# Mixer projections of a streaming-encoder layer as three products of high and low float32r parts, with the low weight parts streamed from DRAM

**Profiler page.** The page is one execution under the profiler, slowest core; times in us unless marked ns, Lnnn a source line. Parts: engine busy times, 40 slices in busy tenths (PEclk is TensorE's granted clock), DMA queues, the critical chain, the costliest instruction groups (busy, mean ns, idle before and its releaser), DMA issues. The chain is left out here.

```text
span 2132.3 us, 30927 instructions
## 1 busy us (share of the span) xinstructions
PE 1996.5 (94%) x11014; PEld 1521.0 (71%) x11015; DVE 888.3 (42%) x2437; ACT 536.6 (25%) x987; POOL 268.3 (13%) x394
## 2 busy tenths in 40 slices
PE   7999999999999999999999689995799999999990
PEld 6776777677867776677767568884777777777770
DVE  0555455545554555455544643335222122121223
ACT  1432233223322332233232622220011111111113
POOL 3000000000000000000000310001122222222225
PEclk9999999999999999999999889997699999999995
DMA  8000000000000000000000334435499987777748
GB/s 309 11 21 20 1 21 21 21 1 20 21 21 1 21 21 21 1 21 21 21 1 11 128 112 157 155 150 236 120 330 304 335 276 248 245 251 245 228 98 325
DMA packets 62221, 243.45 MB, mean 114 GB/s; under 512 B 9946, under 2 KB 12068, under 8 KB 49844
## 3 DMA queue, kind: packets, MB, share of 16 engines
q1 hardware_dynamic: 47732, 189.66, 23.5%
q0 software_dynamic: 14400, 52.44, 10.2%
HBM read 181.26 MB, written 60.82 MB: 114 GB/s over the span
## 5 line engine op out<-in xcount | busy, mean ns | idle before, releaser
L581 PE MATMUL bank<-region,xnT 128*128 128x512 f32 (+1 forms) x1360 | 514.1, 530 | 0.0
L581 PEld LDWEIGHTS bank<-region,xnT 128*128 128x128 f32 x1360 | 231.8, 190 | 225.7 <-issue 221.0
L574 PEld LDWEIGHTS bank<-xnT,region 128*128 128x128 f32 x3264 | 380.4, 196 | 13.7 <-issue 7.7
L574 PE MATMUL bank<-xnT,region 128*128 128x128 f32 x3264 | 383.6, 280 | 3.2 <-DMA region<-w_in 3.2
L1569 PE MATMUL bank<-region 128*128 x1536 | 342.7, 382 | 5.5 <-DVE region L1709 5.5
L1569 PEld LDWEIGHTS bank<-region 128*128 128x128 f32 x1536 | 293.9, 191 | 66.2 <-issue 28.1
L1593 PE MATMUL bank<-region,hidT 128*128 x376 | 173.6, 604 | 0.0
L976 DVE COPY_PREDICATED aT<-lmask,bank 128x128 f32<-128x128 uint8 (+1 forms) x256 | 75.4, 355 | 186.1 <-PE bank L729 182.8
L1717 DVE TENSOR_TENSOR hid<-silu_gate,bank 128x256 f32<-128x256 f32 x48 | 20.2, 421 | 313.2 <-ACT silu_gate L1497 313.2
L1593 PEld LDWEIGHTS bank<-region,hidT 128*128 128x128 f32 x376 | 67.6, 189 | 70.7 <-issue 67.5
L876 DVE SCALAR_TENSOR_TENSOR conv_acc<-conv_in,vec,conv_acc 128x128 f32<-128x128 f32 x408 | 111.6, 347 | 1.2
(11 more groups left out here) (279 smaller groups left out, 2482.1 us busy)
## 6 DMA issues: line engine op xcount, KB each, us to landing
region<-w_gate SPq DMA_DIRECT2D x32, 1024.0 KB, 5.0
region<-w_up SPq DMA_DIRECT2D x32, 1024.0 KB, 7.3
region<-w_down SPq DMA_DIRECT2D x32, 1024.0 KB, 12.0
region<-w_in SPq DMA_DIRECT2D x7, 2048.0 KB, 17.9
yT_dram<-conv_tanh SPq DMA_DIRECT2D x17, 512.0 KB, 2.9
x_in<-x SPq DMA_DIRECT2D x16, 512.0 KB, 3.8
yT<-yT_dram SPq DMA_DIRECT2D x16, 512.0 KB, 4.8
h<-x SPq DMA_DIRECT2D x16, 512.0 KB, 3.2
```

What stands on the lines that cost most here:

```text
L574: mm = nc.tensor.matmul(dst[:, i * P:(i + 1) * P], w_in[:, k, col + i * P:col + (i + 1) * P], xnT[:, k, :], start=(k == 0), stop=(k == KT ...
L581: mm = nc.tensor.matmul(dst, xnT[:, k, :], w_in[:, k, col:col + width], start=(k == 0), stop=(k == KT - 1))
```

**Starting point.**

- time, median of 3 runs: 2136.23 us (2134.17 to 2137.5)
- time of the profiled execution: 2134.14 us, span 2132.3 us
- TensorE busy: 1996.5 us (94%)
- VectorE, ScalarE, GpSimd busy: 888.3, 536.6, 268.3 us
- projections in `channels` (L574), TensorE: 383.6 us, 3264 records
- projections in `tokens` (L581), TensorE: 514.1 us, 1360 records
- moved by DMA: 243.45 MB, mean 114 GB/s

**Computes.**

```python
def hybrid_mixer(xn, w_in, ...):                       # xn = rmsnorm(h, norm1_g)
    z = (xn @ w_in).astype(F32)                        # (2064 x 1024) @ (1024 x 3608)
    qk_m, v_m, o_m, ig, fg, q_g, k_g, v_g, gate_g, code_g = jnp.split(z, ...)
    # widths    1024, 512, 512, 4, 4, 256, 256, 512, 512, 16
    qk_m = silu(causal_depthwise_conv(qk_m, conv_w, conv_b)); q_m, k_m = jnp.split(qk_m, 2, axis=-1)
    h_m = mlstm_heads(q_m, k_m, v_m, ig + gate_b[0], log_sigmoid(fg + gate_b[1]))
    y_m = head_rmsnorm(h_m, m_norm_g) * sigmoid(o_m)
    la = log_sigmoid(code_g @ a_w2 + a_b) / G_TAU
    y_g = head_rmsnorm(gla_heads(q_g, k_g, v_g, la), g_norm_g) * silu(gate_g)
    return concatenate([y_m, y_g]) @ w_out
h = h + hybrid_mixer(rmsnorm(h, norm1_g), ...)
h = h + hierarchical_moe(rmsnorm(h, norm2_g), ...)     # then a final rmsnorm
```

**Change tried.** Every group of 512 columns of the projection is computed token-major as `x_hi @ w_hi + x_hi @ w_lo + x_lo @ w_hi`, where hi is the float32r rounding and lo the rest. The norm gain is folded into the weights, and the tokens' scale is applied when ScalarE reads the product out of PSUM. Groups q, k and GLA q/k are then transposed by TensorE (four transposes of 128x128 each). At the start ScalarE and VectorE split `w_in` in 28 pieces of 512 KB; the high parts stay in SBUF except two pieces, and 30 entries of 512 KB are written to a DRAM tensor and read again in each chunk through a ring of 5 slots. `conv_in`, `v_aug`, `vg`, `gate2` and `misc` become single buffers, the order of v and o is exchanged, and x is transposed before it is normalised.

```diff
+G_Q, G_QKG, G_O, G_V_, G_VG, G_GG = 1, 2, 3, 4, 5, 6
+W_COLUMNS = [C_QK + M_WIDTH, C_QK, C_QG, C_O, C_V, C_VG, C_GG]
+W = 512
+QUARTERS = [2, 3, 0, 1]
+QUARTER = 2 * W
+def lo_entry(g, pos):
+    return 4 * g + pos if g < G_GG else [25, 27, 28, 29][pos]
+def hi_entry(g, pos):
+    return [24, 26][pos] if g == G_GG and pos < 2 else None
+ENTRIES, RING_W = 30, 5
+PER_SLOT = ENTRIES // RING_W
+STAGES = 4
+PIECES = 4 * len(W_COLUMNS)
+HI_WORDS = 6 * KT * W + 4 * W
+REGION = HI_WORDS + RING_W * QUARTER + 2 * KT * MISC
...
+            def load_raw(s):
+                g, pos = divmod(s, 4)
+                k = 2 * QUARTERS[pos]
+                sp.dma_start(stage[s % STAGES].rearrange("p (k n) -> p k n", k=2),
+                             w_rows[:, k:k + 2, W_COLUMNS[g]:W_COLUMNS[g] + W]).then_inc(raw_loaded[s % STAGES], 16)
+            def store_split(s):
+                for e in (hi_entry(*divmod(s, 4)), lo_entry(*divmod(s, 4))):
+                    if e is not None:
+                        sp.dma_start(t["w_split"][e], ring[:, e % RING_W, :].bitcast(F32)).then_inc(ring_stored[e % RING_W], 16)
+            def load_split(m, e):
+                slot, i = e % RING_W, e // RING_W
+                sp.wait_ge(ring_used[slot], m * PER_SLOT + i)
+                sp.dma_start(ring[:, slot, :].bitcast(F32), t["w_split"][e]).then_inc(ring_loaded[slot], 16)
+            for s in range(STAGES):
+                load_raw(s)
...
+            for s in range(PIECES):
+                sp.wait_ge(lo_done, s + 1)
+                if s + STAGES < PIECES:
+                    load_raw(s + STAGES)
+                store_split(s)
+                if s == 3:
+                    sp.wait_ge(x_ss, 1)
+                    sp.dma_start(x_in[:, :], at(t["x"], 0)).then_inc(x_loaded, 16)
+            for slot in range(RING_W):
+                sp.wait_ge(ring_stored[slot], 16 * PER_SLOT)
+            for e in range(RING_W):
+                load_split(1, e)
...
+                def store_yT():
+                    sp.wait_ge(yT_out, c + 1)
+                    sp.dma_start(at(t["yT"], c), yT[:, :, :].rearrange("p a b -> p (a b)")).then_inc(yT_stored, 16)
+                if is_last(c):
+                    store_yT()
+                    return
+                two_on = not (isinstance(c, int) and c + 2 >= CHUNKS)
+                for e in range(ENTRIES):
+                    if e == 4 and two_on:
+                        sp.wait_ge(x_ss, c + 2)
+                        sp.dma_start(x_in[:, :], at(t["x"], c + 1)).then_inc(x_loaded, 16)
+                    if e == lo_entry(G_VG, 3) + 1:
+                        store_yT()
+                    if e + RING_W < ENTRIES:
+                        load_split(c + 1, e + RING_W)
+                    elif two_on:
+                        load_split(c + 2, e + RING_W - ENTRIES)
...
+            def x_high(m, half):
+                act.wait_ge(xT_ready, m + 1)
+                if half == 0:
+                    wait(act, gg_ready, m)
+                nc.scalar.activation(xhi[:, 4 * half:4 * half + 4, :],
+                                     bank[2 + half][:, :].rearrange("p (a b) -> p a b", a=4), ACT.Copy).then_inc(xhi_ready, 1)
+            def x_square(m):
+                act.wait_ge(xT_ready, m + 1)
+                wait(act, x_rs, m)
+                nc.scalar.activation(x_in[:, :], x_in[:, :], ACT.Square, scale=D_MODEL ** -0.5,
                                      accum_out=xss[:, :]).then_inc(x_ss, 1)
+            def split_hi(g):
+                for pos in range(4):
+                    s, e = 4 * g + pos, hi_entry(g, pos)
+                    act.wait_ge(raw_loaded[s % STAGES], 16 * (s // STAGES + 1))
+                    if e is not None:
+                        act.wait_ge(ring_stored[e % RING_W], 16 * (e // RING_W))
+                        act.wait_ge(ring_used[e % RING_W], e // RING_W)
+                    for i in range(2):
+                        k = 2 * QUARTERS[pos] + i
+                        w = nc.scalar.activation(hi_w(g, pos, i), stage[s % STAGES][:, i * W:(i + 1) * W], ACT.Copy,
+                                                 scale=vec[:, R_NORM1 + k:R_NORM1 + k + 1])
+                        if i == 0:
+                            link(w)
+                    w.then_inc(hi_done, 1)
...
+            def out_zk(m, par):
+                act.wait_ge(k_ready, m + 1)
                 act.wait_ge(x_rs, m + 1)
-                act.wait_ge(x_ss, m + 1)
-                nc.scalar.activation(xn[:, :], x_in[:, :], ACT.Copy, scale=xrs[:, :]).then_inc(xn_ready, 1)
-
-            def out_q(m, par):
+                nc.scalar.activation(z[:, :], bank[1][:, :], ACT.Copy, scale=xrs[par][:, :]).then_inc(zk_out, 1)
...
+            def out_k(m):
+                act.wait_ge(k_T, m + 1)
+                nc.scalar.activation(conv_in[:, 4:8, CONV_K - 1:], bank[1][:, :].rearrange("p (a b) -> p a b", a=4),
+                                     ACT.Copy).then_inc(k_out, 1)
...
-            def channels(dst, col, tiles, second_half=None):
-
-                for i in range(tiles):
-                    for k in range(KT):
-                        if second_half is not None and (i, k) == (0, KT // 2):
-                            pe.wait_ge(xnT_ready, second_half)
-                        mm = nc.tensor.matmul(dst[:, i * P:(i + 1) * P], w_in[:, k, col + i * P:col + (i + 1) * P],
-                                              xnT[:, k, :], start=(k == 0), stop=(k == KT - 1))
+            def project(m, g, dst, places=range(4)):
+                for pos in places:
+                    lo, hi = lo_entry(g, pos), hi_entry(g, pos)
+                    if isinstance(m, int) and m == 0:
+                        pe.wait_ge(lo_done, 4 * g + pos + 1)
+                    else:
+                        for e in (lo,) if hi is None else (hi, lo):
+                            pe.wait_ge(ring_loaded[e % RING_W], m * (16 * PER_SLOT) + 16 * (e // RING_W + 1 - PER_SLOT))
+                    if g == 0 and pos % 2 == 0:
+                        pe.wait_ge(xlo_ready, m * 2 + (1 + pos // 2))
+                    for i in range(2):
+                        k = 2 * QUARTERS[pos] + i
+                        first, last = (pos, i) == (0, 0), (pos, i) == (3, 1)
+                        if hi is None:
+                            nc.tensor.matmul(dst, xhi[:, k, :], hi_w(g, pos, i), start=first, stop=False)
+                            mm = nc.tensor.matmul(dst, xhi[:, k, :], lo_w(g, pos, i), start=False, stop=False)
+                            if i == 1:
+                                mm.then_inc(ring_used[lo % RING_W], 1)
+                            mm = nc.tensor.matmul(dst, xlo[:, k, :], hi_w(g, pos, i), start=False, stop=last)
+                        else:
+                            nc.tensor.matmul(dst, xlo[:, k, :], hi_w(g, pos, i), start=first, stop=False)
+                            mm = nc.tensor.matmul(dst, xhi[:, k, :], hi_w(g, pos, i), start=False, stop=False)
+                            if i == 1:
+                                mm.then_inc(ring_used[hi % RING_W], 1)
+                            mm = nc.tensor.matmul(dst, xhi[:, k, :], lo_w(g, pos, i), start=False, stop=False)
+                            if i == 1:
+                                mm.then_inc(ring_used[lo % RING_W], 1)
                 return mm
...
+            def z_T(b):
+                for i in range(4):
+                    mm = nc.tensor.transpose(bank[b][:, i * P:(i + 1) * P], z[:, i * P:(i + 1) * P], ident[:, :])
                 return mm
...
-                tokens(bank[4][:, 0:MISC], S_MISC, MISC).then_inc(misc_ready, 1)
+                dst = bank[4][:, 0:MISC]
+                for k in range(KT):
+                    nc.tensor.matmul(dst, xhi[:, k, :], misc_hi[:, k, :], start=(k == 0), stop=False)
+                    nc.tensor.matmul(dst, xhi[:, k, :], misc_lo[:, k, :], start=False, stop=False)
+                    mm = nc.tensor.matmul(dst, xlo[:, k, :], misc_hi[:, k, :], start=False, stop=(k == KT - 1))
+                mm.then_inc(misc_ready, 1)
...
-            for f in (p_q, p_k, p_qkg, p_v, p_o, p_misc, p_vg):
+            for f in (p_k, p_q, t_k, t_q, p_qkg, t_qkg, p_o, p_v, p_misc, p_vg):
                 f(0)
+            p_gg(0, x_T_between=True)
...
                 last, nxt = is_last(c), 1 - par
                 if not last:
                     p_k(c + 1)
                     p_q(c + 1)
+                    t_k(c + 1)
...
                                              ident[0:M_HEADS, 0:M_HEADS])
                 mm.then_inc(bc_ready, 1)
+                if not last:
+                    t_q(c + 1)
...
                     if g == 1 and not last:
-                        p_v(c + 1)
+                        t_qkg(c + 1)
+                        p_o(c + 1)
                 if level_groups(c):
                     pe.wait_ge(lvl_done, len(LEVEL_GROUPS) - 1)
                 else:
-                    p_v(c + 1)
```

(211 more changed lines are left out.)

129 lines of the change are left out of this document (56 added, 73 removed).

**Estimate beforehand.** The prediction took TensorE to bound the mixer: 16 chunks each about 7.8 us shorter save 125 us and the start loses 48 us, so 2136 - 125 + 48 gives about 2059 us, range 2020 to 2110.

**After the run.** The kernel now needs 2.2% more time.

The changed kernel takes 2182.03 us (median of 4 runs, 2180.18 to 2185.44), against 2136.86 us for the kernel before in the same series. The ratio is 1.0218, with a 95% interval of 1.0205 to 1.0231: it is slower by 2.2%. The profiled execution has a span of 2182.1 us, 49.8 us more than before.

The account below looks back on a forecast made before the run.

Parts of the forecast that it names:

- TensorE bounds the mixer, and a chunk is as long as its products: Mixer chunks: one follows the next after 71.1 us, filled almost wholly with TensorE matmuls; the change saves about 7.8 us each.
- A group of 512 columns costs 5.45 us: Mixer projections: 24 float32r products at 0.22 to 0.23 us each; seven groups fall from 50.4 to 38.2 us.
- Waits of 1 us for other engines per chunk, where cover is shorter: TensorE in each chunk: 1 us of waits allowed, as fewer products cover the chain behind the gate and work elsewhere.
- Waits of 1 us for the ring per chunk: GLA v to q groups: entries taken every 1.36 us but delivered every 1.6 us, so 1 us was allowed.
- The clock: TensorE's clock in the chunks: the prediction gave no term and no size for it.
- The small group, 1 us more: Small projection group in each chunk: eight more TensorE instructions, costing about 1 us.
- The start gives back 48 us: Kernel start: 30 MB pass the queue before the ring fills, about 100 us at 300 GB/s, losing 48 us.
- The 55 us for the first load: Start of the kernel before: it waits for 14.7 MB at 270 GB/s, 55 us.
- The strongest way to the other side: Ring transfers late throughout, chunks over 68.5 us, start 60 us longer: 2154 us, slower than before; chance 0.07.

**Why the prediction was wrong.**

**The main cause.** The kernel became slower (2182.0 against 2136.9 us) although TensorE has less to do, because the store of the output tile yT stood ahead of a ring refill in the program of the DMA queue. That program runs in order, so a refill whose slot was free waited for a store whose data came late. In the traced chunk the slot was free from about 657.5 us, but the queue issued nothing until the store went out at 660.9 us; the DMA engines were at a share of 0.04 and 0.14 in the two stretches of 2 us from 658 to 662 us, and TensorE stood from 661.7 to 666.2 us. That happened once in each chunk: 65 us of waits in 980 us. With the store moved four places down, the same bytes moved, the kernel took 2086.1 us, 96 us less than the changed kernel and 2.4% less than the kernel before.

**Step by step.**

- *TensorE bounds the mixer, and a chunk is as long as its products.* Right for the kernel before (busy 973 of 980 us). It was wrong to keep it as the only bound afterwards: in the changed kernel TensorE idles for 69 of 980 us.
- *A group of 512 columns costs 5.45 us.* Nearly right. The products stand 0.233 us apart and not 0.227, so a group takes 5.6 us, 1 us more per chunk in all. It is not the stream: with no ring traffic in the chunks the pace was 0.233 us too. What makes it slower than in the router phase (0.227) was not found. The Trainium skill, page "TensorE: Matmul & The Clock Gate", section "Back-to-back issue gap", gives a distance of N/2.4 + 2.5 ns, 216 ns for 512 columns, for the isolated gap, and about 131 ns for a sustained stream. The trace has 233 ns here, above both, and the measurement decides.
- *Waits of 1 us for other engines per chunk, where cover is shorter.* They did not come: the changed kernel has none that the kernel before had not (0.5 us per chunk for VectorE in both). Only without streaming did 0.3 us of them show.
- *Waits of 1 us for the ring per chunk.* This is the step that failed. The rates were compared (51 us of transfer in a chunk of 62), and the run of groups from GLA v to q was looked at, but only by rate. The order of the queue's program was not followed: what each issue waits for, and what stands behind it. The wait is 4.7 us per chunk. With the store moved it is 1.8 us, at a place where the DMA engines are full (share 1.03 at 417 GB/s from 626 to 636 us of that trace, where 325 GB/s were reckoned with). If that rest is the rate's, which was not tested, the 1 us allowed for it was near.
- *The clock.* The prediction had no term for it, and this failed too. The kernel before runs 2.2 us of each 70.5 us chunk at 1.2 GHz, the changed one 13.4 of 71.9 us. On average 2.0 us of that lie inside the wait, so 11.4 us of work run at half speed; that loses 5.7 us against 1.1 us before. The wait brings most of it: with the store moved 5.1 us per chunk remain at 1.2 GHz. In the changed kernel 6.8 of the 13.4 us begin with the wait, 3.7 at the end of the small group, and 2.9 among the recurrence products and transposes, where all falls of the kernel before lie. The Trainium skill, page "TensorE: Matmul & The Clock Gate", section "HAM oscillation — how this bites in real kernels", describes a matmul loop in which each wait for a DMA lets the clock fall so that the next block starts slow. The trace agrees with that rule: in the traced chunk the granted clock is 0.50 from 2.5 us before the end of the wait until 4.3 us behind it.
- *The small group, 1 us more.* Its own time was right (24 products at 0.11 us for 16), its effect not. A second fall of the clock begins within these 24 narrow products, without any wait. With 8 of them and the store moved, 1.5 us per chunk are left at 1.2 GHz, and the kernel takes 2047.8 us, 38 us less than with the store moved alone; about 28 us of that are the products left out.
- *The start gives back 48 us.* The right sign, half the size: 25.2 us. The 55 us for the first load were right (the transfers end by 54 us), but two terms were off. The start before was not over with the loads, since TensorE went on with the first chunk's projections until 69.8 us; and the longer start moved its data at 340 GB/s, not 300, so that the ring's first refill could go out at 87.8 us and not at 100.
- *The strongest way to the other side.* It named late ring transfers and a longer start and put a chance of 0.07 on them. The transfers were late, but once per chunk and by order, not throughout and by rate.

The sum per chunk, with the sizes measured for the groups, the wait and the clock: 70.5 - 11.2 (groups at 5.6 us, where they took 50.4 in all) + 1.4 (transposes) + 1.0 (small group) = 61.7; + 4.7 (wait) + 4.6 (clock, 5.7 - 1.1) = 71.0 us, against 71.9 measured. About 1 us is not assigned. The same sum for the kernel without streaming gives 61.7 + 0.3 (small waits for VectorE) + 1.0 (clock, 4.1 us at 1.2 GHz: 2.1 - 1.1) = 63.0 us against 64.0. So that 1 us is there without the ring's traffic too; whether it lies in the new order of the products was not tested. For the whole kernel, 16 chunks longer by 1.4 us and a start longer by 25 us give 2136 + 22 + 25 = 2183 us, against 2182 measured. The start, 23 us better than predicted, hid a part of what the chunks lost.

What stays open: why 512-column products stand 0.233 us apart here, the last 1 us, and what makes the clock fall among the recurrences, as it already did before.

**What to carry to other kernels.**

When loads that feed the bottleneck and a store of late results share one engine's instruction stream, write down for each issue what it waits for and what stands behind it: a free slot and free bandwidth help nothing behind a blocked store. Put such a store behind the refills that are due while its data is still being made (here four refills later), or in another engine's stream (that was not tried here). And when a change brings a wait on TensorE, ask for its second price, that of the slow clock behind it: here the waits of 4.3 to 5.2 us cost some 3 us more per chunk, while behind those of up to 1.4 us, with the store moved, no fall began in the next 9 us.

**What the runs showed of the hardware.**

- The granted clock fell to 0.5 with TensorE never idle, in the course of narrow products and transposes. It did so already in the kernel before, in 9 of 14 chunks, among those of the recurrences. In the chunk traced with the store moved, it fell at the end of 24 products of 24 columns that had followed the products of the recurrences; the next 512-column products then stood 0.43 us apart. It fell there in 9 of 14 chunks. With 8 products in the same place it stayed at 1.0 in all 14, and the mean granted clock over 980 us rose from 0.96 to 0.98.
- A stream into SBUF beside the matmuls (252 GB/s over 980 us, against 22 GB/s) left their distance unchanged: 0.233 us with it and without it.
- The profiled execution after the store was moved had a span of 2098.9 us, and the median time was 2086.1 us, with runs from 2083.4 to 2100.7: the executions of this kernel spread more than those of the kernel before (2134.2 to 2136.6). The mean granted clock goes with it: 0.938 and 0.941 in the two longest, 0.943 to 0.947 in the other four.
